# Transposed rows read from memory for the third and fourth block of a decoder layer, scaled on VectorE in the product's buffer

## The edit

A second copy of the last 1,024 rows of the prompt, transposed, is an input of the kernel. For blocks 2 and 3 GpSimd loads it, changed to bf16, straight into `hT`. The squares and row scales are still made from the rows as before, but at other places: the first two tiles before the first two tanh of the block ahead, the last two before its zb gates; the loads of the last two tiles are issued ahead of the convolution's `u_in`. TensorE spreads the 512 row scales over the partitions of one bank (`x_spread`, between two zb projections), and VectorE multiplies each of the eight channel chunks in place by the gain and by that bank (`scale_h`), after the block's three GLU operations and before the score maxima. The scaling, the transposes and the copies of these two blocks' tiles are gone; block 1 is prepared as before. (`copy_h`, `scale_x` and `transposes` have the same edit at every place, shown once.)

```diff
+TURNED = (2, 3)
...
+    xT = din("xT", (128, 8, 1024))
...
+        def x_read(k):
+
+            return (c_ssq if k[1] in TURNED else v_xh), NP[k] + 1
...
+            if s == "xr":
+                return v_hx, 8 * (k[1] - 1)
...
             def project(b, g, j):
                 p = free_bank(on, g, b, j)
                 c = CH[g, j]
-                on.wait_ge(v_ht, NP["p", b, 3] + 1)
+                if b not in TURNED:
+                    on.wait_ge(v_ht, NP["p", b, 3] + 1)
                 if c < 13:
                     on.wait_ge(*w_cast(NW["w", c]))
                 else:
                     on.wait_ge(d_wa[(c - 13) // 4], 16)
                 for k in range(8):
+                    if b in TURNED:
+                        on.wait_ge(v_hx, 8 * (b - 2) + k + 1)
                     i = pe.matmul(p[:], lhsT=win[:, c, k, :], rhs=hT[b % 2][:, k, :], start=(k == 0), stop=(k == 7))
                 fills(i, g, b, j)
+
+            def x_spread(b):
+
+                p = free_bank(on, "xr", b)
+                for t in range(4):
+                    n = NP["p", b, t]
+                    on.wait_ge(g_rsn, n + 1)
+                    i = pe.transpose(out=p[:, t * 128:(t + 1) * 128], in_=rsn[:, n % 8:n % 8 + 1].to_broadcast([128, 128]), identity=idf[:])
+                fills(i, "xr", b)
...
                 project(b, "zb", 1)
+                if b + 1 in TURNED:
+                    x_spread(b + 1)
                 project(b, "zb", 2)
...
                 scores(b, 3)
-                if nxt:
+                if b == 0:
                     transposes(*nxt[0])
...
@@ -692,7 +717,9 @@
                 n = NP[k]
                 x, s, v = x_tile(k)
                 on.wait_ge(s, v)
-                if xh_before(n) is not None:
+                if b in TURNED:
+                    on.wait_ge(c_ssq, n)
+                if xh_before(n) is not None and PREP[xh_before(n)][1] not in TURNED:
                     on.wait_ge(*full("ht", *PREP[xh_before(n)]))
                 if n >= 8:
                     on.wait_ge(g_rsn, n - 7)
...
                 for j in range(3):
+                    if b + 1 in TURNED and j < 2:
+                        square_x(*nxt[j])
                     tanh(b, j)
                     if b == 0 and j < 2:
                         cast_w(4 + j)
                 if b == 3:
                     out_square(S, 0)
-                if b:
-                    for k in nxt[:2]:
-                        square_x(*k)
                 copy_q(b, 0)
                 copy_q(b, 1)
                 if b == 1:
                     conv_out_s()
                 gate_x(b, 0)
                 gate_x(b, 1)
+                if b + 1 in TURNED:
+                    for k in nxt[2:]:
+                        square_x(*k)
                 for j in range(3):
...
-                if nxt:
+                if b == 0:
                     square_x(*nxt[2])
...
+            def scale_h(b, k):
+                h = hT[b % 2][:, k, :]
+                on.wait_ge(d_xT[b - 2], 16)
+                on.wait_ge(*full("xr", b))
+                dve.scalar_tensor_tensor(out=h, in0=h, scalar=cst[:, C_GN + k:C_GN + k + 1], in1=bank_of("xr", b)[:], op0=ALU.mult,
+                                         op1=ALU.mult).then_inc(v_hx, 1)
...
-                else:
-                    for k in nxt[:2]:
-                        scale_x(*k)
...
+                if b + 1 in TURNED:
+                    for k in range(8):
+                        scale_h(b + 1, k)
...
-                if nxt:
+                if b == 0:
                     copy_h(*nxt[0])
...
-                if nxt:
+                if b == 0:
                     scale_x(*nxt[2])
...
                 if n >= 8:
-                    on.wait_ge(v_xh, n - 7)
+                    if PREP[n - 8][1] in TURNED:
+                        on.wait_ge(*full("xr", PREP[n - 8][1]))
+                    else:
+                        on.wait_ge(v_xh, n - 7)
...
+                if b + 1 in TURNED:
+
+                    on.wait_ge(*full("bg", b - 1, 2))
+                    pool.dma_start(out=hT[(b + 1) % 2][:], in_=xT[:, :, 512 * b - 512:512 * b], max_dma_last_dim=4096).then_inc(d_xT[b - 1], 16)
+                for k in nxt[:2] if b == 0 else nxt:
                     rsqrt_x(*k)
...
-                    on.wait_ge(v_xh, x_before(n) + 1)
+                    on.wait_ge(*x_read(PREP[x_before(n)]))
...
                 if b:
                     for j in range(3):
                         u_out(sp, on, b, j)
-                    u_in(sp, on, b)
                 for k in NEXT[b][2:]:
                     load_x(*k)
+                if b:
+                    u_in(sp, on, b)
...
+        m["xT"] = np.ascontiguousarray(x_prompt[c][1024:].T.reshape(8, 128, 1024).transpose(1, 0, 2))
```

More of the change, by code:

```diff
@@ L226, in build_nc @@
         v_max, v_pn, v_pt, v_self, v_idb, v_s = sem("score_max"), sem("p_norm"), sem("p_turned"), sem("dve_self"), sem("ident_bf16"), sem("dve_sample")
+        v_hx = sem("h_scaled")
+        d_xT = [sem("dma_xT%d" % i) for i in range(2)]
         v_maxs, v_pns, v_pts, v_om, v_outxs = sem("score_max_s"), sem("p_norm_s"), sem("p_turned_s"), sem("o_masked_s"), sem("out_x_s")
```

## What the kernel has to compute

```python
def rmsnorm(x, g):
    xf = x.astype(jnp.float32)
    out = xf * lax.rsqrt(jnp.mean(xf * xf, axis=-1, keepdims=True) + EPS)
    return (out * g.astype(jnp.float32)).astype(x.dtype)
...
def mixer_layer(x, ctx_a, ctx_b, mk, mv, g_norm, w_in, w_conv_a, b_conv_a,
                w_conv_b, b_conv_b, ln_g, ln_b, w_out):
    bsz, slen, _ = x.shape
    h = rmsnorm(x, g_norm)
    proj = h @ w_in
...
    conv_a, new_ctx_a = causal_dwconv(ctx_a, cg_a * v_a, w_conv_a, b_conv_a)
    out_a = bg_a * conv_a * jax.nn.silu(z_a)
    u_b = a_b * jax.nn.sigmoid(g_b)
    conv_b, new_ctx_b = causal_dwconv(ctx_b, u_b, w_conv_b, b_conv_b)
    out_b = jax.nn.silu(layernorm(conv_b, ln_g, ln_b)) * jax.nn.silu(z_b)
    q = q_x.reshape(bsz, slen, N_XHEADS, XHEAD_DIM)
    out_x = cross_attn(q, mk, mv) * jax.nn.silu(z_x)
    mixed = jnp.concatenate([out_a, out_b, out_x], axis=-1)
    return x + mixed @ w_out, new_ctx_a, new_ctx_b
```

## Baseline

| what | value |
|---|---|
| median of 3 runs | 387.71 us |
| the profiled execution | 383.93 us, span 382.4 us |
| TensorE matmul busy | 324.3 us (85%) |
| VectorE busy | 239.8 us (63%) |
| ScalarE busy | 166.7 us (44%) |
| share of the chain that ended last: PE, DVE, DMA | 54%, 19%, 8% |
| L416, first product, x800 | 184.0 us, 386 ns each |
| L404, transposes of rows, x136 | 12.4 us |
| L699, square and sum of a tile, x16 | 16.9 us, 1,056 ns each |
| the stretch 220 to 243 us | TensorE 23.00 us busy, VectorE 6.92, DMA share 0.84 |
| the stretch 243 to 259 us | TensorE 15.28 us busy, VectorE 12.85, ScalarE 15.04, DMA share 0.98 |

### Profiler output for the unedited kernel

How to read it: one execution, slowest core, us unless ns; L and a number is a source line. 1 busy time by engine, 2 the same in 40 slices (tenths; PEclk the granted TensorE clock), 3 DMA queues, 4 the chain that set the end, 5 groups by cost and what they waited for, 6 DMA issues and landing times.

```text
span 382.4 us, 7260 instructions; the slowest of 8 cores (375.4 to 382.4 us)
## 1 busy us (share of the span) xinstructions
PE 324.3 (85%) x2384; PEld 162.2 (42%) x2384; DVE 239.8 (63%) x466; ACT 166.7 (44%) x352; POOL 72.7 (19%) x137
## 2 busy tenths in 40 slices
PE   0489857758899999969897999998979999989991
PEld 0334345324458445424453444445534444444440
DVE  0635064339899673267899752488997631688965
ACT  2533423558231235499243325694152313961322
POOL 2308067001210231101300341003002301001011
PEclk9999968969999999999999999999999999999997
DMA  6997989999969477792510159994000639400014
GB/s 178 295 323 250 265 265 168 182 241 170 159 109 238 169 215 246 177 299 84 111 57 0 55 187 163 202 304 81 0 1 33 232 91 287 187 3 0 0 57 165
DMA packets 26484, 59.75 MB, mean 156 GB/s; under 512 B 3280, under 2 KB 12128, under 8 KB 26432
## 3 DMA queue, kind: packets, MB, share of 16 engines
q1 hardware_dynamic: 17856, 39.26, 34.3%
q0 software_dynamic: 7728, 19.34, 24.9%
q10 hardware_dynamic: 864, 0.69, 0.7%
HBM read 57.38 MB, written 12.34 MB: 182 GB/s over the span
## 4 chain that ended last, share of the span: by engine, by line
PE 54%; DVE 19%; issue 10%; DMA 8%; POOL 3%; ACT 3%; DVEq 1%; POOLq 0%; SPq 0%; ACTq 0%
PE pb L416 32%; PE pb L503 12%; DMA win<-w_in 5%; PE pb L428 4%; DMA szb<-xp 3%; DVE hT L967 3%; DVE acc L1046 2%; DVE sza L1051 2%; DVE p L1007 2%; POOL u L392 1%; DVE cb L1034 1%; DVE u L1085 1%; DVE acc L1042 1%; DVE stg L1020 1%; DVE yy L1079 1%
## 5 line engine op out<-in xcount | busy, mean ns | idle before, releaser
L416 PE MATMUL pb<-hT,win 128*128 128x512 bf16 x800 | 184.0, 386 | 7.4 <-DMA win<-w_in 5.9
L416 PEld LDWEIGHTS pb<-hT,win 128*128 128x128 bf16 x800 | 77.1, 99 | 101.9 <-issue 18.9
L503 PE MATMUL pb<-wout,u 128*128 128x512 bf16 x256 | 57.3, 379 | 5.3 <-DVE u L1055 3.8
L801 ACT ACTIVATE yq<-stg 128x1024 bf16<-128x1024 f32 x17 | 18.0, 1059 | 58.5 <-DVE stg L1108 58.5
L503 PEld LDWEIGHTS pb<-wout,u 128*128 128x128 bf16 x256 | 24.7, 98 | 36.1 <-issue 8.7
L998 DVE TENSOR_REDUCE nmx<-pb 128x2 f32<-128x512 f32 x32 | 20.6, 685 | 19.6 <-PE pb L439 19.6
L770 ACT ACTIVATE p<-pb,nmx 128x256 bf16<-128x256 f32 x64 | 29.9, 498 | 3.8 <-DVE nmx L998 3.8
L1108 DVE TENSOR_TENSOR stg<-stg,pb 128x512 f32<-128x512 f32 x34 | 22.8, 685 | 12.0 <-PE pb L503 11.6
L1099 DVE SCALAR_TENSOR_TENSOR stg<-stg,rs,gfin 128x1024 f32<-128x1024 f32 (+1 forms) x18 | 21.9, 1224 | 10.4 <-POOL rs L1332 10.2
L404 PE MATMUL pb<-idb,xh 128*128 128x128 bf16 x136 | 12.4, 244 | 18.2 <-DVE xh L947 18.2
L1329 POOL TENSOR_SCALAR rs<-ss 128x1 f32<-128x1 f32 x17 | 5.0, 291 | 117.6 <-ACT yq L801 117.6
(11 more groups left out here) (150 smaller groups left out, 416.0 us busy)
## 6 DMA issues: line engine op xcount, KB each, us to landing
stg<-xp SPq DMA_DIRECT2D x16, 512.0 KB, 13.5
xpr<-xp SPq DMA_DIRECT2D x14, 512.0 KB, 8.5
stg<-w_in SPq DMA_DIRECT2D x13, 512.0 KB, 8.5
yp<-stg POOLq DMA_DIRECT2D x12, 512.0 KB, 3.5
u<-ud SPq DMA_DIRECT2D x27, 135.0 KB, 5.0
win<-w_in POOLq DMA_DIRECT2D x3, 1024.0 KB, 28.6
stg<-w_mem SPq DMA_DIRECT2D x4, 512.0 KB, 15.7
wout<-w_out POOLq DMA_DIRECT2D x1, 2048.0 KB, 45.2
```

The lines of the kernel that those rows point to most:

```text
L416: i = pe.matmul(p[:], lhsT=win[:, c, k, :], rhs=hT[b % 2][:, k, :], start=(k == 0), stop=(k == 7))
L503: i = pe.matmul(banks[t, half][:], lhsT=o[:, k, t * 128:(t + 1) * 128], rhs=wout[:, k, half * 512:(half + 1) * 512], start=(k == 0), stop= ...
L801: act.activation(out=yq[2], in_=x_res((b, t))[0], func=AF.Square, accum_out=ss2[:, n % 4:n % 4 + 1]).then_inc(c_sq2, 1)
```

## Forecast, written ahead of the run

TensorE was taken to carry the kernel (matmul 85% of the span), with VectorE's and ScalarE's softmax and gate chain pacing later parts of blocks two and three. Losing 2 to 3 us in each, about +5 us, gave 392.5 us, range 386.5 to 399.

## Measured

The edit cost 6.3% of the run time.

The changed kernel takes 417.65 us (410.34 to 422.96, 4 runs) against 387.91 us before: the ratio is 1.0635, with a 95% interval of 1.0522 to 1.0747. The forecast was 392.5 us.

What follows compares the result with a forecast made beforehand.

Steps and rivals of the forecast that it cites:

- eight operations ahead of the score maxima: VectorE, blocks two and three: added scalings wait for the four row scales and end near 251 us, past the maxima's 243.32.
- the transposed rows, 1 MB behind cache loads of 11.5 us each half, should land about when the scales do: Load for each prepared block: expected to land about when the row scales exist, near 244.5 to 246 us.
- later would add: Remark on the load of transposed rows: landing after the row scales would cost more time; no size given.
- the sum: Removed work and waits against added operations and late scales: 2 to 3 us lost per block, about +5 us.
- the last two row tiles being loaded right after the third GLU operation: Start of a block: these tiles are asked for only after the third GLU, which ends at 231.6 us.
- the tiles that 8.5 us were reckoned for: Last two row tiles: 8.5 us to land, then squares and power, giving row scales near 244.5 to 246 us.
- the chain of softmax start about 7 us late: VectorE before the score maxima: its eight operations finish near 251 us instead of the maxima starting at 243.32.
- some 5 us of that come back: Per block: regained from the removed copies and scalings on VectorE and TensorE's old waits.
- TensorE's wait ahead of the output projection: Blocks two and three: TensorE waits 2.05 us for its last gate there; counted among the old waits partly regained.
- the transposes of two blocks: TensorE: four groups of eight transposes removed per block prepared, 1.8 us each block.
- the eight scalings: VectorE, per block: eight added operations on 128x512 with a bank as operand, some 0.69 us each, 5.5 us.

## Looking back

### Why the prediction was wrong

The main cause of the slowdown is that loads landed late in the first 30 us or so of the second and third block, where the DMA engines were busy most of the time even before the change (a share of 0.69 and then 0.89 in the second block, of 0.84 and then 0.98 in the third). Two parts of the change brought it about. The first is the load of transposed rows, 1 MB more in that stretch: with seven eighths of it left out, the kernel took 402.28 us, 1.029 times the time of before in place of 1.0635. The second is the order on SyncE, which puts two row tiles of 512 KB ahead of the convolution's input. In a kernel with the small load and with the scalings late in the block, putting the tiles back behind that input, with their squares and powers, took 399.64 us to 389.36, or 1.0326 to 1.0058. In points of the 6.35 lost that is 3.45 and 2.7, about 13 and 10 us, taken away one after the other in this order. What is left, 0.6 points in the kernel with both undone, is no more than what its late scalings cost: TensorE waits some 3.0 us for them in each of the two blocks.

- **Direction: right, by a mechanism that exists but is the smaller part.** The forecast said that eight operations ahead of the score maxima, waiting for late row scales, lose 2 to 3 us in each of two blocks. With the load out of the way of the third block, that block was 4.05 us longer than before (83.05 against 79.0 us, medians of the cores), and that includes the delay by the row tiles. But taking the spread and the scalings away from there altogether, with the load as it is, left the kernel at 1.0691 times the time of before: TensorE waited at the convolutions instead, and 6.0 us for the scalings at their new place.
- **The step that failed: "the transposed rows, 1 MB behind cache loads of 11.5 us each half, should land about when the scales do".** They took 23.5 and 28.2 us. Alone, in the quiet end of a block, the same load took 10.3 us. The landing time of a load of half the size was carried over without asking what else ran then, though the trace of before gave a DMA share of 0.84 and 0.98 for just these stretches of the third block. The forecast's "later would add" had no price. In the third block it landed 6.5 us after the scales had been spread, in the second before them; it cost more by what it did to other loads.
- **What the sum left out: the other loads.** It had a remark on a late load and no term for what the load does to those already there. On the slowest core the nine large pieces of the convolution's input issued by SyncE in the third block took 16.5 us at the median to land, and 5.6 before the change; TensorE waited 7.5 us in the second block for the history that the sample's convolution reads, for which no core had waited over 0.2 us. On the other cores that wait was 4.1 to 7.3 us. When only the scalings' wait for the load was taken away, the ratio was still 1.0556, and the second block did not get shorter at all: the neighbours' delay is the larger part.
- **What the sum took for free: the reordering.** It reckoned with the last two row tiles being loaded right after the third GLU operation, ahead of the convolution's input, and gave this order no price. It delayed what TensorE needed first. It did not even bring the scales in time: the tiles that 8.5 us were reckoned for, the median over the whole kernel, were squared at 254.98 and 258.24 us, 11 to 13 us after their issues near 244.3 and 244.9. In this very stretch of the trace of before such tiles had taken 10.4 us.
- **What came back was less than reckoned.** The forecast had the chain of softmax start about 7 us late and some 5 us of that come back. On the slowest cores the first score maximum came 17.4 us later in the third block (40.8 us into it against 23.4), and that block became 14.2 us longer, so some 3 us came back. The single terms were near: TensorE's wait ahead of the output projection fell from 2.05 to 0.86 us, the transposes of two blocks are gone, and the eight scalings cost 5.35 us in a row against 5.5 estimated.
- **A price that was not reckoned:** the waits let TensorE's clock fall. Its mean granted clock on the slowest core went from 0.972 to 0.945, and a convolution of 32 matmuls behind a wait took 3.60 us in place of 1.91.

The trace agrees with the Trainium skill, page "DMA: Bandwidth & Descriptors", section "Issuing engines are not separate DMA queues": DMAs started by GpSimd and by SyncE run on the same 16 engines and interleave. Here, with a GpSimd load of 1 MB beside them and two tiles ahead, SyncE's pieces went from 5.6 to 16.5 us; with an eighth of that load and the tiles still ahead they took 9.6. The Trainium skill's table of measured bandwidth on the same page, section "Bandwidth", has 6.15 us for 1 MB issued by GpSimd, without the time to issue it; the measurement decides, and no run here was under 10.2 us for the whole load, which reads 2 MB as f32 and writes 1 MB as bf16.

What stays open: why the tiles' order hurts some cores by 10 us and others hardly, and whether transposed rows could gain anything with a load that is both early and clear of the history in the second block, the tiles in their old place and scalings that hold up nobody. That was not tried with the whole load.

### What to carry to other kernels

Before a load is added to a stretch, read the DMA share of that stretch, not the load's size: in a share of 0.8 to 1.0 a new megabyte here cost its own landing and that of the loads beside it, and the wait showed on an engine that has nothing to do with the change. The same holds for an order on an issuing queue: what is moved ahead delays what stood there, so ask which of the two is needed first. And where the metric is the slowest of several cores, compare the spread of the cores as well as one trace.

### What the runs showed that was not expected

- A row of GB/s can mislead for a load with a change of type. In the kernel with the early load, ahead of the third block, no other load ran beside it; the DMA's busy tenths and GB/s in 40 slices from 215 to 236 us:

```profile
DMA  0000000000003599999999999630000005980000
GB/s 0 0 0 0 0 0 0 0 0 0 0 0 10 53 166 189 98 119 84 125 176 207 207 209 195 113 49 0 0 0 0 0 0 234 414 351 0 0 0 0
```

  At nine tenths busy the row gives 84 to 209 GB/s for it; the store of results behind it has 414 at nine tenths and 351 at eight. But the row counts the bytes as written: two such loads raise the bytes of all DMA packets by 2.08 MB over the kernel and the bytes read from HBM by 4.20 MB. By what it read, the load moved twice these figures.
- Issuing becomes slower as well: the twelve pieces of the convolution's input in the third block took SyncE 13.96 us to issue after the change, 8.99 before. In the three kernels with the whole load in that stretch it was 13.7 to 14.3 us, in the five others 8.8 to 11.3.

```profile
245.65 13.96 SPq L403 DMA_DIRECT2D u<-ud  x12
```

- An early load can be no help: issued some 28 us sooner in relation to the start of the second block, behind the cached keys and values, it took 32.7 us and left the block at 97.5 us, against 98.05 with the load at its place.
